# Two transformer blocks in one kernel: the last down product as seven products of half size (Winograd's form of Strassen) in place of eight

**Trace summary.** How to read it: one execution, slowest core, us unless ns; L and a number is a source line. 1 busy time by engine, 2 the same in 40 slices (tenths; PEclk the granted TensorE clock), 3 DMA queues, 4 the chain that set the end, 5 groups by cost and what they waited for, 6 DMA issues and landing times.

```text
span 1540.6 us, 20988 instructions
## 1 busy us (share of the span) xinstructions
PE 1524.7 (99%) x8659; PEld 1247.2 (81%) x8659; DVE 875.1 (57%) x1587; ACT 610.8 (40%) x1046; POOL 44.9 (3%) x82
## 2 busy tenths in 40 slices
PE   7999999999999999999999999999999999999999
PEld 5777887788888888888888887777889888888887
DVE  6679886765366753232333476886476654556332
ACT  4453334652322532222232364766434443344220
POOL 1000000000000000000000011100001000000000
PEclk9999999999999999999999999999999999999999
DMA  9322121146344254222322114110123323322321
GB/s 389 142 78 105 57 74 64 56 168 229 110 160 167 98 177 164 96 82 96 109 94 98 56 66 185 56 56 2 56 84 109 113 79 109 110 96 68 124 68 55
DMA packets 44887, 165.83 MB, mean 108 GB/s; under 512 B 5108, under 2 KB 5236, under 8 KB 43640
## 3 DMA queue, kind: packets, MB, share of 16 engines
q1 hardware_dynamic: 44792, 164.50, 30.3%
HBM read 162.38 MB, written 2.10 MB: 107 GB/s over the span
## 4 chain that ended last, share of the span: by engine, by line
PE 94%; DVE 4%; ACT 1%; issue 0%; DMA 0%; POOL 0%; SPq 0%; DVEq 0%
PE bank L572 89%; PE bank L584 4%; DVE wl L1778 1%; DVE AR L1790 1%; DVE G L1797 0%; DVE AR L2100 0%; DMA CST<-in_cst 0%; DVE X L1790 0%; DVE ST L1790 0%; ACT AR L1656 0%; DVE Hl L1790 0%; ACT L1656 0%; DVE PRMT L1790 0%; DVE AR L1793 0%; ACT wh L1253 0%
## 5 line engine op out<-in xcount | busy, mean ns | idle before, releaser
L1253 ACT ACTIVATE wh<-raw 128x1024 fp32r<-128x1024 f32 (+1 forms) x197 | 206.0, 1048 | 396.9 <-PE bank L572 388.5
L1778 DVE TENSOR_TENSOR wl<-raw,wh 128x1024 fp32r<-128x1024 f32 (+1 forms) x197 | 236.5, 1209 | 143.1 <-ACT wh L1253 142.4
L572 PE MATMUL bank<-wh,Hh 128*128 128x512 f32 (+1 forms) x784 | 315.5, 402 | 1.1 <-DVE Hl L1790 0.7
L572 PE MATMUL bank<-wh,Hl 128*128 128x512 f32 (+1 forms) x784 | 303.6, 387 | 0.0
L572 PE MATMUL bank<-wl,Hh 128*128 128x512 f32 (+1 forms) x784 | 302.8, 386 | 0.0
L572 PE MATMUL bank<-Hh,wh 128*128 128x512 f32 (+2 forms) x712 | 268.5, 377 | 0.2
L572 PE MATMUL bank<-Hl,wh 128*128 128x512 f32 (+2 forms) x712 | 266.9, 375 | 0.0
L572 PE MATMUL bank<-Hh,wl 128*128 128x512 f32 (+2 forms) x712 | 266.9, 375 | 0.0
L572 PEld LDWEIGHTS bank<-wh,Hh 128*128 128x128 f32 x784 | 147.4, 188 | 36.9 <-issue 9.7
L572 PEld LDWEIGHTS bank<-wh,Hl 128*128 128x128 f32 x784 | 147.2, 188 | 30.7
L572 PEld LDWEIGHTS bank<-wl,Hh 128*128 128x128 f32 x784 | 147.6, 188 | 25.8
(11 more groups left out here) (252 smaller groups left out, 1857.8 us busy)
## 6 DMA issues: line engine op xcount, KB each, us to landing
raw<-in_wst SPq DMA_DIRECT2D x268, 512.0 KB, 3.4
AR<-in_wst SPq DMA_DIRECT2D x8, 1024.0 KB, 11.2
X<-in_x SPq DMA_DIRECT2D x8, 512.0 KB, 5.8
AR<-in_wst SPq DMA_DIRECT2D x5, 512.0 KB, 5.2
out<-X SPq DMA_DIRECT2D x8, 256.0 KB, 2.1
CST<-in_cst SPq DMA_DIRECT2D x1, 1619.0 KB, 12.5
raw<-in_wst SPq DMA_DIRECT2D x4, 296.0 KB, 2.7
BC<-in_bc SPq DMA_DIRECT2D x2, 512.0 KB, 9.4
```

The costliest lines, as they stand in the source:

```text
L572: return e.matmul(o, l, r, start=start, stop=stop, skip_group_check=True)
L1253: e.activation(HI[slot[i]][:, 0:width(i)], raw[:, i % NR, 0:width(i)], ACT.Copy).then_inc(*w_hi.mark(i))
L1778: e.tensor_tensor(LO[slot[i]][:, 0:n], raw[:, i % NR, 0:n], HI[slot[i]][:, 0:n].bitcast(f32), SUB).then_inc(*w_lo.mark(i))
```

**Timings so far.**

| | before |
|---|---|
| measured time | 1543.43 us |
| span of the profiled execution | 1540.6 us |
| busy share of TensorE, VectorE, ScalarE, GpSimd | 99%, 57%, 40%, 3% |
| granted TensorE clock | 9 in all 40 slices |
| chain of work that ended last | TensorE 94%, VectorE 4%, ScalarE 1% |
| DMA over the span | 165.83 MB, mean 108 GB/s |
| a 512 KB chunk of weights, from issue to landing | 3.4 us median |

**Reference program.**

```python
def second_block(x, ...):
    h = x
    for l in range(DEPTH):
        ...
        u = causal_dwconv(rms_norm(h, ffn_norm[l]) @ w_up[l], conv_w[l], conv_b[l])
        gate, up = jnp.split(u, 2, axis=-1)
        h = h + (jax.nn.silu(gate) * up) @ w_down[l]      # D_FF = 2816, D_MODEL = 1024
    return h
```

**Change tried.** The last down product is computed with halves of all three matrices: the left side A (tokens x 2816) in halves of tokens and of the inner dimension, the weights B in halves of the inner dimension and of columns, four quarters each, and seven products of quarters or of sums of quarters in place of eight. The inner dimension is halved by tiles, even against odd: a pair p is tiles 2p and 2p+1. The seven products are named "1", "2", "5", "7" (first pass over the weights) and "6", "3", "4" (second pass, the same chunks loaded again as `2dn+`). Each takes 11 pairs x 2 row tiles x 3 matmuls of 512 columns.

- Weights: in the first pass a pair of chunks gives two quarters as they are (one split of 1024 columns) and two sums (VectorE, 1024 columns, then a split of 1024). In the second pass a pair gives one quarter (512 columns; every other pair puts it beside another in a shared buffer) and two sums, the first made by GpSimd in two steps of 512 columns, the second from it by VectorE (512), then a split of 1024.
- Left side: GpSimd makes the sums of ACTV quarters, two steps of 256 columns for each pass and pair; ScalarE and VectorE split 768 + 256 columns of a pair for the first pass, 768 for the second.
- Output: each product is added on VectorE to one or three quarters of X, 18 additions of 128 x 512 in place of 8; the pairs 7 to 10 of the second pass are taken row tile by row tile in groups of two pairs.
- Buffers in the ring, the order of ticks and the stores are fitted to this. Nothing else is changed.

```diff
     block("2dn", "w_down_2", 22, [(0, 1024)], 1)
+    block("2dn+", "w_down_2", 22, [(0, 1024)], 1)
...
+HELD = (7, 8, 9, 10)
+def seven_order():
+    rows = (0, 1)
+    steps = [(z, (p,), rows) for p in range(8) for z in "1257"]
+    steps += [(z, (p,), rows) for pair in ("12", "57") for p in (8, 9, 10) for z in pair]
+    steps += [("6", (0,), rows), ("6", (1,), rows)] + [(z, (p,), rows) for p in (0, 1) for z in "34"]
+    steps += [(z, (p,), rows) for p in range(2, HELD[0]) for z in "634"]
+    return steps + [(z, HELD[i:i + 2], (r,)) for r in rows for i in (0, 2) for z in "634"]
+def shared_right(p):
+    return p > 0 and p % 2 == 0
+SEVEN = ('2dn',)
...
+    def seven(key):
+        for z, pairs, rows in seven_order():
+            p, second = pairs[-1], key + "+" * (z in "634")
+            freed = []
+            if 1 in rows and z in "24":
+                freed = [place[second, 2 * q] for q in pairs]
+            elif z == "7" or 1 in rows and z == "3" and p % 2 == 0:
+                freed = [place[second, 2 * p + 1]]
+            ticks.append((key, (z, pairs, rows), place[second, 2 * p + 1], freed))
...
-    down("2dn")
+    seven("2dn")
...
+                if key.rstrip("+") in SEVEN:
+                    p, second = j // 2, key[-1] == "+"
+                    share = second and shared_right(p)
+                    if at + 1 - NR not in used or len(avail) < 2 - share or k < summed[(p + second) % 2] or rank[at] > here + ahead:
+                        break
+                    if second and p >= 9 and len(avail) > 1:
+                        avail.sort(key=lambda a: -a[0])
+                    for c in (at,) if share else (at, at + 1):
+                        slot[c], before[c] = avail.pop(0)
+                    if share:
+                        slot[at + 1], before[at + 1] = slot[at - 1], None
+                    sums_at[k + second].append(at)
+                    first, then = (at + 1, at) if second else (at, at + 1)
+                    hi_at[k].append(first)
+                    done[k + 1].append(first)
+                    hi_at[k + 1 + second].append(then)
+                    done[k + 2 + second].append(then)
+                    late[k + 1] += [at, at + 1]
+                    summed[(p + second) % 2] = k + 2 + second
+                    at += 2
+                    continue
...
+        TSUM = [CST[:, o0 + 1024 * i:o0 + 1024 * i + 1024] for i in (0, 1)]
+        BANKS = {z: b for zs, b in (("16", (0, 4)), ("53", (1, 5)), ("74", (2, 6)), ("2", (3, 7))) for z in zs}
+        RIGHT = {"1": (0, 0), "2": (0, 512), "5": (1, 0), "7": (1, 512), "6": (0, 0), "4": (0, 512)}
+        LEFT = {"1": 0, "5": 1, "2": 2, "7": 3, "6": 0, "3": 1, "4": 2}
+        SDIFF = {"dn": [A(13312 + 256 * i, 256) for i in (0, 1)], "2dn": [G[:, 256 * i:256 * i + 256] for i in (0, 1)]}
...
+            def seven(key, freed, each=lambda t: None):
+                for z, pairs, rows in w.steps(key):
+                    second = z in "634"
+                    for p in pairs:
+                        i, bh, bl = right(key, z, p)
+                        on.wait_ge(*w_lo.of(i))
+                        on.wait_ge(*dve.of((key, "left", p, second)))
+                        for r in rows:
+                            b = BANKS[z][r]
+                            if p == 0:
+                                claim(b)
+                            x = mm3(bank[b][:, :], left(z, p, r), (bh, bl), p == 0 and not second, p == 10)
+                            events = [(key, z, r)] * (p == 10)
+                            if r == rows[-1] and (z in "247" or z == "3" and p % 2 == 0) and 1 in rows:
+                                events.append(("used", i))
+                            if events:
+                                x.then_inc(*dense.mark(*events))
+                            if p == 10 and (z, r) in freed:
+                                free[b] = freed[z, r]
+                            if p == 10 and z in "34":
+                                each(2 * r + "34".index(z))
...
+                key, j = chunks[i][:2]
+                if key.rstrip("+") in SEVEN:
+                    hi, pair = HI[slot[i]], raw[:, ring(i) & 2:(ring(i) & 2) + 2, :]
+                    if key[-1] == "+" and j % 2:
+                        a = 512 * shared_right(j // 2)
+                        src, hi = raw[:, ring(i), 512:1024], hi[:, a:a + 512]
+                    elif key[-1] != "+" and j % 2 == 0:
+                        on.wait_ge(*landed(i + 1))
+                        src, hi = pair[:, :, 0:512], hi.rearrange("p (a n) -> p a n", a=2)
+                    else:
+                        on.wait_ge(*dve.of(("tsum", i - j % 2)))
+                        src = TSUM[half_of(i)]
+                    e.activation(hi, src, ACT.Copy).then_inc(*w_hi.mark(i))
+                    return
...
+            def left_high(key, p, second, freed=()):
+                on.wait_ge(*pool.of((key, "left", p, second)))
+                for ready in [*left_free(key, p, second), *freed]:
+                    on.wait_ge(*ready)
+                to, pair = left_out(p, second, Hh, EHF), ACTV[:, 2 * p:2 * p + 2, :].rearrange("p a s -> p (a s)")
+                if second:
+                    x = e.activation(to, pair[:, 256:1024].rearrange("p (z r q) -> p z r q", z=3, r=2), ACT.Copy)
+                else:
+                    e.activation(to[:, 0:768], pair[:, 0:768], ACT.Copy).then_inc(*act.mark())
+                    x = e.activation(to[:, 768:1024], SDIFF[key][p % 2], ACT.Copy)
+                x.then_inc(*act.mark((key, "left", p, second)))
...
+                if key.rstrip("+") in SEVEN:
+                    hi, lo, pair = HI[slot[i]], LO[slot[i]], raw[:, ring(i) & 2:(ring(i) & 2) + 2, :]
+                    if key[-1] == "+" and k % 2:
+                        a = 512 * shared_right(k // 2)
+                        src, hi, lo = raw[:, ring(i), 512:1024], hi[:, a:a + 512], lo[:, a:a + 512]
+                    elif key[-1] != "+" and k % 2 == 0:
+                        src, hi, lo = pair[:, :, 0:512], hi.rearrange("p (a n) -> p a n", a=2), lo.rearrange("p (a n) -> p a n", a=2)
+                    else:
+                        src = TSUM[half_of(i)]
+                    e.tensor_tensor(lo, src, hi.bitcast(f32), SUB).then_inc(*w_lo.mark(i))
+                    return
+                e.tensor_tensor(LO[slot[i]][:, 0:n], raw[:, ring(i), 0:n], HI[slot[i]][:, 0:n].bitcast(f32), SUB).then_inc(*w_lo.mark(i))
+            def right_sums(i):
+                to = TSUM[half_of(i)]
+                if chunks[i][0][-1] == "+":
+                    on.wait_ge(*pool.of(("t2", i)))
+                    e.tensor_tensor(to[:, 512:1024], raw[:, ring(i + 1), 0:512], to[:, 0:512], SUB).then_inc(*dve.mark(("tsum", i)))
+                    return
+                on.wait_ge(*landed(i))
+                on.wait_ge(*landed(i + 1))
+                pair = raw[:, ring(i):ring(i) + 2, :]
+                e.tensor_tensor(to.rearrange("p (a n) -> p a n", a=2), pair[:, :, 512:1024], raw[:, ring(i), :].rearrange("p (a n) -> p a n", a=2), SUB).then_inc(
+                    *dve.mark(("tsum", i)))
+            w = Weave(ticks, lambda k: [[consume(i) for i in done_at[k]], [right_sums(i) for i in sums_at[k]]])
...
+            def left_low(key, p, second):
+                on.wait_ge(*act.of((key, "left", p, second)))
+                hi, lo = left_out(p, second, Hh, EHF).bitcast(f32), left_out(p, second, Hl, ELF)
+                pair = ACTV[:, 2 * p:2 * p + 2, :].rearrange("p a s -> p (a s)")
+                if second:
+                    tt(lo, pair[:, 256:1024].rearrange("p (z r q) -> p z r q", z=3, r=2), hi, SUB, (key, "left", p, second))
+                else:
+                    tt(lo[:, 0:768], pair[:, 0:768], hi[:, 0:768], SUB)
+                    tt(lo[:, 768:1024], SDIFF[key][p % 2], hi[:, 768:1024], SUB, (key, "left", p, second))
...
-            def add_rows(t):
-                for n in (0, 1):
-                    xs = X[:, t, 512 * n:512 * n + 512]
-                    on.wait_ge(*dense.of(("2dn", t, n)))
-                    tt(xs, xs, bank[2 * t + n][:, :], ADD, ("2dn", t, n))
-
-            down("2dn", add_rows)
+                        tt(in_halves(ACTV[:, k, :]), by_half(ys[0]), by_half(ys[1]), MUL, ("2up", "act", k))
+            def add_product(z, r, *tiles, event=None):
+                on.wait_ge(*dense.of(("2dn", z, r)))
+                for h, n in tiles:
+                    xs = X[:, 2 * r + h, 512 * n:512 * n + 512]
+                    own()
+                    tt(xs, xs, bank[BANKS[z][r]][:, :], ADD, *[("2dn", *event)] if event and (h, n) == tiles[-1] else [])
+            for z, pairs, rows in w.steps("2dn"):
+                for p, second in left_at(z, pairs):
+                    left_low("2dn", p, second)
+                if (z, pairs) == ("7", (9,)):
+                    for r in (0, 1):
+                        add_product("1", r, (0, 0))
```

(178 more changed lines are left out.)

9 lines of the change are left out of this document (5 added, 4 removed).

**Outcome.** Change in run time: +2.0%.

The changed kernel takes 1574.11 us (1573.7 to 1575.55) beside 1543.21 us of the kernel before: ratio 1.0203, 95% interval 1.019 to 1.0215, 31 us slower. The forecast was 12 us faster.

A forecast was written before the change was run, and what follows sets the result against it. TensorE was taken to bound the kernel through an unbroken line of matmuls. Fewer matmuls, gaps and tail summed as -15.0 + 2 + 1 = -12 us, giving 1531.5 us, range 1528 to 1563.

The forecast's parts named there:

- 15 us off the path: Last down product: 462 matmuls in place of 528, 66 fewer at 0.227 us each, 15.0 us off.
- VectorE keeps up: Last down product: 102 us of VectorE against 104.7 us of TensorE, so VectorE keeps up barely.
- 2 us of gaps: Last down product: gaps between TensorE's matmuls, counted as 2 us lost.
- The rival: Last down product: GpSimd's sums and VectorE contend in SBUF, 4.8 us more a pair, 35 us over TensorE, 1564 us; slower 0.36.
- The matmuls after a gap were counted at full clock: Last down product: matmuls taken at 0.227 us each, with no term for slower ones.
- The tail: After the last matmul: one addition follows, three of the block before may still be draining; at most 1 us lost.
- The loads keep up: Last down product: loads double from about 103 GB/s, and idle transfers have long enough to bring them.

The follow-up runs named there:

- the powers: Changed kernel with each GpSimd sum replaced by a power of 4 or 6 columns, sums left out of the result; 1549.34 us, ratio 1.0042.

**Why the prediction was wrong.**

The change takes 66 of 528 matmuls out of the last down product and forecast was 12 us faster; the kernel became 31 us slower. The main cause of the outcome is that GpSimd's sums and VectorE's two-input instructions hold each other up while both move data in SBUF. With GpSimd's sums cut to eight columns the kernel took 1542.3 us in place of 1574.1; with GpSimd kept busy as long, but on four to six columns, it took 1549.3 us. So of the 42.6 us between the forecast and the measured time some 25 us are the mutual hold-up, some 7 us GpSimd's own time in the chain, and 11 us remain with almost no GpSimd work: waits at the start and at the turn of the passes, and slower matmuls behind them.

- **15 us off the path by 66 fewer matmuls of 0.227 us: right as a count.** Without gaps the 462 matmuls would fill 104.7 us in place of 119.7. But TensorE ceased to set the pace of the product.
- **VectorE keeps up, 102 us of work beside 104.7 us, and so only 2 us of gaps: the step that failed.** The count of instructions was sound: with GpSimd's sums cut, the first pass ran without gaps at 5.44 us for a pair of weight chunks (24 matmuls), VectorE busy 19.2 of 20 us. What the sum left at nothing is what GpSimd adds to them. Each GpSimd sum of 256 columns put 0.53 us on VectorE and each of 512 columns 1.1 us. In a pair of the first pass that is four of the former: 4.8 + 4 x 0.53 = 6.9 us, measured 6.77, against TensorE's 5.44. Over the product 44 x 0.53 + 22 x 1.1 = 47 us would fall on VectorE if every sum met it; it was busy 133.2 us in the product of the changed kernel and 96.5 us with the sums cut, 36.7 us less, and its slack was 3 us.
- **The rival, 1564 us because GpSimd's sums and VectorE's instructions hold each other up: the right mechanism, summed too low and given the smaller chance (0.36 for slower against 0.57 for faster).** It took 4.8 us more of VectorE for each of 11 pairs and said 35 us over TensorE's share. Its own terms give more: 102 + 53 us, less the 7 us of work outside the product, are 43 us over 104.7, and the time 1572 us. That this comes near the measured 1574 is in part luck, as VectorE was held up by 36.7 us and not 53, while the turn of the passes and the clock cost what the sum did not have. The rival was read as open because a 1024-column split took 1.23 us beside a GpSimd instruction of eight columns; but that instruction moves no data to speak of, and GpSimd instructions of 1.63 us on six columns left VectorE at 1218 ns as well. The row bore on GpSimd's time, not on the data it moves, and was no evidence against. The Trainium skill, "SBUF — State Buffer", section "Who interferes with whom", says that a VectorE instruction with two SBUF inputs contends with a GpSimd instruction that reads SBUF; the trace agrees: 0.68 us alone, 1.78 us beside. The Trainium skill, "GPSIMD Engine Reference", section "Elementwise — side-by-side cycle accounting", gives some 2.6 cycles an element, an estimate of 1.1 us for 512 columns at the 1.2 GHz of that page; the 1.1 us measured agrees with that.
- **2 us of gaps: too few, apart from GpSimd.** With GpSimd's sums cut to eight columns there remained 11 us to the forecast. TensorE stood idle for 8.1 us of the product, 2.1 of them at its start behind the last convolution on VectorE and most of the rest at the turn of the passes, where VectorE has eight additions of 0.69 us, the first low parts of the second pass and waits for ScalarE's copies. To put the additions earlier, with the sums cut, gained nothing (1543.0 us against 1542.3): the wait of 4.0 us for a bank became one of 4.5 us for weights. Which share of it is VectorE's work and which the round trip to ScalarE was not separated.
- **The matmuls after a gap were counted at full clock.** After the 4.0 us gap they followed each other in 0.43 us in place of 0.227, the lower of the clock's two levels (1.2 in place of 2.4 GHz), for some 6 us. Such matmuls made some 4.6 us of the loss with the sums cut, and some 11 of the 46 us that the product of the changed kernel lost against its 104.7.
- **The tail, at most 1 us lost: right.** From the last matmul to the end of the span there were 3.2 us before and 3.5 after. **The loads keep up: right**, 229 GB/s in the first pass with the sums cut, with no gap for TensorE.

With the sums made by VectorE itself and GpSimd idle the kernel took 1566.6 us: still slower than before, since VectorE then has some 6.4 us of work for a pair (4.8 + 4 x 0.39; measured 6.45), but 7.5 us faster than with the help. The work that was handed to GpSimd cost VectorE more than it would have cost to do it: 36.7 us in place of 31.7 over the product. Where a sum meets a VectorE instruction it is 1.1 us in place of 0.65 for 512 columns, 0.53 in place of 0.39 for 256.

**What to carry to other kernels.**

Before two-input work is moved to GpSimd beside a VectorE that has such work too, charge VectorE up to 2.1 ns for each column that GpSimd takes (all of it where the two meet, 36.7 of 47 us over this product); VectorE itself needs about 1 ns a column and a fixed 0.1 us, so the move relieves nothing where VectorE is near full. A form of a product with fewer multiplications takes time off TensorE only while the sums it wants fit into the slack of the engine that makes them, here 3 us; and a row in which the two engines meet is evidence only if both move as much data as in the case at hand. Count waits of 2.5 us and more twice over: once for the wait and once for the slower matmuls that stood behind each of them here.

**What was not expected of the hardware.**

- The time that a GpSimd sum puts on VectorE's instruction does not depend on that instruction's width: 512, 768 and 1024 columns (0.68, 0.95 and 1.22 us alone) all came to 1.1 us more beside a sum of 512 columns (2.32 us for 1024 at the most), and 0.53 us more beside one of 256.
- GpSimd pays as well, though its durations in the profile are rough: a sum of 256 columns that took 0.92 us when it met VectorE least took 1.3 to 1.7 us beside it; one of 512 took 1.3 us at the least and up to 2.4. Even sums of eight columns, 0.20 us at the least, had a mean of 0.94 us for the 28 of them that write ACTV, while VectorE lost nothing beside them.
- The matmuls are slower behind some waits and not behind others. In the changed kernel they came 0.43 us apart behind each of the five waits of 2.5 to 5.8 us, and at 0.23 us behind those of 1.0 to 1.4 us in the first pass. The wait of 2.13 us at the start of the product is the same in seven profiles: in four of them (with GpSimd's sums cut; with these cut and the additions earlier; with the additions earlier alone; with all sums on VectorE) matmuls 0.43 us apart follow within 2 us, in three (the changed kernel; the powers; only the left sums cut) none do. What decides between the two is not shown.
